# Lag-kernel and state-output products of a state-space mixer that alternate between the two halves of TensorE's rows

**Trace summary.** One profiled execution on the slowest core, in us unless ns is written; L12 is line 12 of the kernel. 1 busy time (PEld: TensorE's weight loads), 2 busy tenths in 40 slices (PEclk: granted clock), 3 DMA queues, 4 the chain that ended last, 5 costly groups with the idle time before them and its releaser, 6 DMA issues.

```text
span 1245.6 us, 18792 instructions
## 1 busy us (share of the span) xinstructions
PE 1199.0 (96%) x6336; PEld 1016.8 (82%) x6336; DVE 820.4 (66%) x1379; ACT 518.9 (42%) x975; POOL 431.0 (35%) x392
## 2 busy tenths in 40 slices
PE   7999999989999998999999999999999999999996
PEld 6998888878888886888788888888878888888875
DVE  5524473267888886575686888866588758555585
ACT  6513111247777774344242333332233336433531
POOL 0089331143555630000624686766464400000000
PEclk9999999999999998999999999999999999999998
DMA  9242343276566522123312566563643249955641
GB/s 347 86 102 84 137 109 114 102 208 188 137 151 152 118 61 68 51 80 124 110 68 93 211 228 236 187 234 129 225 152 126 93 151 349 337 198 182 213 149 68
DMA packets 82391, 191.72 MB, mean 154 GB/s; under 512 B 21478, under 2 KB 21526, under 8 KB 81164
## 3 DMA queue, kind: packets, MB, share of 16 engines
q1 hardware_dynamic: 70220, 148.06, 34.3%
q0 software_dynamic: 11824, 42.04, 12.8%
q10 hardware_dynamic: 288, 0.85, 0.2%
HBM read 133.41 MB, written 56.91 MB: 153 GB/s over the span
## 4 chain that ended last, share of the span: by engine, by line
PE 85%; DVE 6%; ACT 3%; issue 3%; DMA 3%; SPq 0%; DVEq 0%; POOL 0%; ACTq 0%
PE ps L2373 9%; PE ps L2374 9%; PE ps L2375 9%; PE ps L2318 7%; PE ps L2392 5%; PE ps L2394 5%; PE ps L2393 5%; PE ps L512 4%; PE ps L514 4%; PE ps L513 3%; PE ps L2227 3%; PE ps L2346 2%; PE ps L2348 2%; PE ps L2347 2%; PE ps L2208 2%
## 5 line engine op out<-in xcount | busy, mean ns | idle before, releaser
L2392 PE MATMUL ps<-dn_hi 128*128 128x512 f32 x308 | 121.0, 393 | 1.8 <-DVE dn_lo L1223 1.7
L2393 PE MATMUL ps<-dn_lo,dn_hi 128*128 128x512 f32 x308 | 120.5, 391 | 0.0
L2394 PE MATMUL ps<-dn_hi,dn_lo 128*128 128x512 f32 x308 | 120.4, 391 | 0.0
L2373 PE MATMUL ps<-t_hi,s_hi 128*128 128x512 f32 x304 | 118.4, 390 | 0.5 <-DVE s_lo L1223 0.5
L2374 PE MATMUL ps<-t_lo,s_hi 128*128 128x512 f32 x304 | 118.3, 389 | 0.0
L2375 PE MATMUL ps<-t_hi,s_lo 128*128 128x512 f32 x304 | 118.3, 389 | 0.0
L1157 ACT ACTIVATE dn_hi<-rw 128x1024 fp32r<-128x1024 f32 x77 | 81.1, 1059 | 86.3 <-DMA rw<-wd_scratch 34.0
L1223 DVE TENSOR_TENSOR ev<-ps,ev 128x512 f32<-128x512 f32 x133 | 89.3, 683 | 41.2 <-PE ps L2375 41.0
L1223 DVE TENSOR_TENSOR dn_lo<-rw,dn_hi 128x1024 fp32r<-128x1024 f32 x77 | 91.8, 1219 | 26.2 <-ACT dn_hi L1157 25.4
L1223 DVE TENSOR_TENSOR ptl<-ps,pth 128x512 fp32r<-128x512 f32 (+1 forms) x120 | 76.2, 636 | 26.0 <-ACT pth L1016 24.5
L1122 ACT ACTIVATE s_hi<-s_sum 128x512 fp32r<-128x512 f32 x72 | 44.5, 628 | 116.3 <-PE ps L2375 66.7
(11 more groups left out here) (306 smaller groups left out, 3102.2 us busy)
## 6 DMA issues: line engine op xcount, KB each, us to landing
rw<-hid_scratch SPq DMA_DIRECT2D x77, 256.0 KB, 3.8
op_f<-w_down POOLq DMA_DIRECT2D x11, 1024.0 KB, 6.9
wd_scratch<-op_f POOLq DMA_DIRECT2D x11, 1024.0 KB, 4.6
rw<-wd_scratch SPq DMA_DIRECT2D x44, 256.0 KB, 4.7
hid_scratch<-ol_f SPq DMA_DIRECT2D x10, 1024.0 KB, 5.1
w_raw<-w_stream SPq DMA_DIRECT2D x18, 512.0 KB, 4.0
raw_b<-w_stream SPq DMA_DIRECT2D x18, 512.0 KB, 6.3
rw<-w_down SPq DMA_DIRECT2D x33, 256.0 KB, 4.4
```

The source lines that it names most:

```text
L2373: pe.matmul(out, s_hi[:, j, k], x_hi[:, k, :], start=k == 0, stop=False)
L2392: pe.matmul(out, a_hi, b_hi, start=k == 0, stop=False)
L2393: pe.matmul(out, a_hi, b_lo, start=False, stop=False)
L2394: return pe.matmul(out, a_lo, b_hi, start=False, stop=k == KH - 1)
```

**Old kernel.**

| what | value |
|---|---|
| time, median of 3 (lowest to highest) | 1245.16 us (1244.22 to 1251.18) |
| profiled execution, span | 1245.6 us |
| TensorE busy (matmuls) | 1199.0 us, 96% |
| TensorE weight loads busy | 1016.8 us, 82% |
| VectorE, ScalarE, GpSimd busy | 820.4, 518.9, 431.0 us |
| TensorE's share of the chain that ended last | 85% |
| granted TensorE clock in the 40 slices | 9 tenths or more in 38 of them, 8 in the other two |

**Task.**

```python
ug = u.reshape(bsz, seq, SSM_GROUPS, SSM_GROUP)
x_re = jnp.einsum('bsgc,gpc->sbgp', ug, bbar_re)
x_im = jnp.einsum('bsgc,gpc->sbgp', ug, bbar_im)
...
_, _, h_re, h_im = lax.associative_scan(_complex_affine_combine, elems, axis=0)
y = (jnp.einsum('sbgp,gcp->bsgc', h_re, c_re)
     - jnp.einsum('sbgp,gcp->bsgc', h_im, c_im))
y = y.reshape(bsz, seq, SSM_WIDTH) + d_skip * u
g = jax.nn.gelu(y)
return g * jax.nn.sigmoid(g @ w_glu + b_glu)
```

**Change tried.** The lag-kernel loop runs over two pairs of banks, and inside a pair each product of an even group is followed by the same product of an odd group, which reads the other half of the rows and writes another bank. ScalarE takes the banks in the order 0, 2, 1, 3. The state-output loop, which did all even groups and then all odd ones, now alternates between an even and an odd group of the same index, real part and then imaginary part; their banks differ too. The products and their number are the same.

```diff
--- before.py
+++ after.py
@@ -964,8 +964,8 @@
                 act.wait_ge(s5_pe, S5_PE["mb_mm"] + a + 1)
                 ins = act.activation(mb[:, a // 2, 4 * (a % 2):4 * (a % 2) + 4, :], quarter(a), ACT.Copy)
             ins.then_inc(s5_act, 1)
-            for a in range(4):
-                act.wait_ge(s5_pe, S5_PE["kl_mm"] + a + 1)
+            for n, a in enumerate((0, 2, 1, 3)):
+                act.wait_ge(s5_pe, S5_PE["kl_mm"] + n + 1)
                 ins = act.activation(kl[0:CH, group_at(a, 0):group_at(a, 3) + 1:2, :],
                                      ps[0:CH, 4 + a, :].rearrange("p (g c) -> p g c", g=4), ACT.Copy)
             ins.then_inc(s5_act, 1)
@@ -2138,14 +2138,16 @@
                 last.then_inc(s5_pe, 1)
             pe.wait_ge(s5_act, S5_ACT["mb_out"] + 1)
             pe.wait_ge(s5_pool, S5_POOL["d_done"] + 1)
-            for a in range(4):
+            for a in range(2):
                 for b in range(4):
-                    g = group_at(a, b)
-                    r, j = slice(ST * (g % 2), ST * (g % 2 + 1)), g // 2
-                    out = ps[0:CH, 4 + a, b * P:(b + 1) * P]
-                    pe.matmul(out, bbar[r, 0, j, :], dre[r, j, 0:TS, :], start=True, stop=False)
-                    last = pe.matmul(out, bbar[r, 1, j, :], dim_[r, j, 0:TS, :], start=False, stop=True)
-                last.then_inc(s5_pe, 1)
+                    for n, (lhs, rhs) in enumerate(((bbar[:, 0], dre), (bbar[:, 1], dim_))):
+                        for bank in (a, a + 2):
+                            g = group_at(bank, b)
+                            r, j = slice(ST * (g % 2), ST * (g % 2 + 1)), g // 2
+                            last = pe.matmul(ps[0:CH, 4 + bank, b * P:(b + 1) * P], lhs[r, j, :], rhs[r, j, 0:TS, :],
+                                             start=n == 0, stop=n == 1)
+                            if b == 3 and n == 1:
+                                last.then_inc(s5_pe, 1)
             pe.wait_ge(s5_act, S5_ACT["kl_out"] + 1)
             for r in range(2):
                 for g in range(G):
@@ -2162,13 +2164,12 @@
 
             for g in range(G):
                 pe.matmul(y_out(g), ut[:, g, :], tz[:, g, :], start=bank_of(g)[1] == 0, stop=False)
-            for half_ in range(2):
-                r = slice(ST * half_, ST * (half_ + 1))
-                for j in range(NJ):
-                    out = y_out(2 * j + half_)
-                    pe.matmul(out, hs[r, 0, j, :], dre[r, j, 1:TS + 1, :], start=False, stop=False)
-                    last = pe.matmul(out, hs[r, 1, j, :], dim_[r, j, 1:TS + 1, :], start=False,
-                                     stop=bank_of(2 * j + half_)[1] == 3)
+            for j in range(NJ):
+                for n, table in enumerate((dre, dim_)):
+                    for half_ in range(2):
+                        r = slice(ST * half_, ST * (half_ + 1))
+                        last = pe.matmul(y_out(2 * j + half_), hs[r, n, j, :], table[r, j, 1:TS + 1, :], start=False,
+                                         stop=n == 1 and bank_of(2 * j + half_)[1] == 3)
             last.then_inc(s5_pe, 1)
             steps(pe, 8, 10, qk_step)
             pe.wait_ge(s5_act, S5_ACT["gelu_done"] + 1)
```

**Effect.** Run time went down by 0.61%.

The kernel takes 1238.63 us after the change, the median of 17 runs (1236.73 to 1242.68), and 1244.74 us before it, the median of 17 runs (1242.36 to 1251.18). The ratio is 0.9939 with a 95% interval of 0.9925 to 0.9954, a gain of 5.7 to 9.3 us; the medians themselves lie 6.11 us (0.49%) apart. The two profiled executions have spans of 1237.7 and 1245.6 us.

A forecast was written before the change was run, and what follows sets the result against it. The prediction took TensorE to bound the kernel where the change acts. Net gains of 2.7 us from the lag kernels and 3.0 us from the state outputs summed to 5.7 us, giving 1239.5 us, range 1236.5 to 1244.

The forecast's parts named there:

- That TensorE bounds this part and the gain travels to the end: State-space products: TensorE almost never waits, so a shorter queue there shortens the span; 5.7 us if all reaches the end.
- the two waits that the prediction named: TensorE waits for ScalarE's copies: 0.85 us ahead of the lag-kernel products and 0.68 us ahead of the input products.
- That passes in different halves of the rows overlap: Both stages: neighbours in the same half queue at 106 to 109 ns a pass; in different halves they overlap.
- The passes of the state outputs: State-output stage: 64 passes at 57 to 69 ns take 3.7 to 4.4 us for 7.0, gain say 3.0.
- the one place in the kernel before where the half changes: State outputs, 215.21 to 215.76 us: 8 passes take 0.55 us instead of 0.88, 69 ns a pass.
- The lag kernels: Lag-kernel stage: 64 passes at about 57 ns take 3.6 us for 6.8; with an extra tail copy, net gain 2.7.
- The rival, load-bound and stalling products at 120 ns a pass: State outputs: 128-column weights and two open accumulations stall passes; kernel about 1246 or 1252 us; slower by over 0.5%: 0.04.
- The total and the chances: Whole kernel: 1239.5 us, 5.7 us less; chances 0.36 faster by over 0.5%, 0.60 within 0.5%, 0.04 slower.

**Why the prediction was right in its mechanism and its range, and a little low in one term.**

**The main cause.** The kernel became faster, by 0.61% as the ratio is estimated (interval 0.46% to 0.75%) and by 6.11 us or 0.49% between the medians, because products over 64 states in one half of TensorE's rows now run side by side with products in the other half. The lag-kernel stage went from 7.41 to 4.81 us and the state-output stage from 7.00 to 3.77 us, 5.83 us together, with the same 64 recorded passes in each (two for a product) and a granted clock of 1.00 in both stages before and after. A kernel that alternates between banks as the change does, but within one half of the rows, took as long as before (ratio 1.0001, interval 0.9981 to 1.0021, state outputs 7.00 us). Each part alone shortens its own stage by what it does in the whole: 3.77 us for the state outputs and 4.82 us for the lag kernels.

**That TensorE bounds this part and the gain travels to the end.** Right as far as the attention, by the trace. From the product behind the state outputs to the attention 54.46 us passed before and after, and no wait of TensorE ahead of the attention grew other than the one at ScalarE's copies of the lag kernels. Besides the two waits that the prediction named there is a third in the state-space part, 0.8 us for ScalarE ahead of the gating products, and it is the same before and after. To the end of the kernel the gain is shown by the times alone, whose interval of 5.7 to 9.3 us holds the 5.83.

**That passes in different halves of the rows overlap.** Right. The Trainium skill, page "TensorE: Matmul & The Clock Gate", Part 3, says that products too small for the whole array can be addressed to different tiles of it and run concurrently. The trace agrees: a group of passes every 0.22 us holds four where it held two.

**The passes of the state outputs.** The prediction allowed 57 to 69 ns a pass, near the 59 ns of the input products at the lower end and with the one place in the kernel before where the half changes at the upper, and took 3.0 us as the gain. This is the term that was set too small, by 0.2 us: strictly alternating, 64 passes took 3.77 us to the start of the next product, about 59 ns each, and the gain is 3.23 us. The 69 ns belong to longer blocks: in a kernel where the halves change only every eight passes, 8 passes took 0.55 us in this stage, just as at that one place.

**The lag kernels.** Predicted were a gain of 3.2 us in the passes, 0.5 us given back to a second copy in the tail, and 2.7 us net. The stage gained 2.60 us, as the passes gained 3.07 us (from 6.77 to 3.70 us, first product to the start of ScalarE's last run of copies) and TensorE's wait at the end grew from 0.68 to 1.15 us, by 0.47. The mechanism was right, and the sizes to within 0.1 us.

**The rival, load-bound and stalling products at 120 ns a pass.** It did not happen: four loads of weights of 128 columns are recorded in 0.31 us beside the matmuls, and a pass took 59 ns.

**The total and the chances.** The prediction said 1239.5 us (1236.5 to 1244), 5.7 us less, and gave 0.60 to a change of less than half a per cent (6.2 us) and 0.36 to a larger gain. The sum was good: the stages gained 5.83 us. The kernel takes 1238.63 us, 0.9 us less than said, of which 0.4 us is the kernel before, which has a median of 1244.74 us in 17 runs where the first three had 1245.16. Which of the two classes came is not settled, since half a per cent lies in the interval; the estimate of the ratio, 0.61%, is in the less likely one, and the medians, 0.49%, in the likelier. What the prediction had too low is the term of the state outputs, by 0.2 us.

The distance between the 5.83 us of the stages and the 7.6 us of the estimated ratio stays open; the interval holds both. In the two profiled executions the largest differences outside the stages are 2.2 us in the down projection, where the kernel before was granted a clock of 0.91 for 20 us, and 0.8 us the other way, where GpSimd waited 6.22 us for a transfer instead of 5.45 and TensorE behind it 1.33 us instead of 0.49. The first did not come from the change: four other kernels took 211.1 to 211.3 us for the down projection, two of them with a lag-kernel stage as short as after the change, where the kernel before took 212.8. The second may: with only the lag kernels alternating the wait of TensorE was 1.19 us, but with both stages alternating in larger blocks, and the lag kernels as fast, it was 0.59. So it stays open too.

**What to carry to other kernels.**

Where products use only half of TensorE's rows, count in the timeline how many passes start every 0.22 us (two passes of 128 columns, one behind the other). Two groups that lie in different halves and write different banks can be put side by side by the order of the program alone, and the time of the passes falls to about half, here from 7.00 to 3.77 us. Alternate finely: four passes of one half and then four of the other still overlapped in full with weights of 16 columns, eight and eight with weights of 128 columns gave up 1.2 of the 3.2 us. Count what it costs that two banks finish at once, since one engine empties them: here TensorE waited 0.47 us longer for ScalarE.

**What the runs showed of the hardware that was not expected.**

By the recorded starts, TensorE began passes of one half ahead of passes of the other half that stand earlier in the program. In the kernel where the lag kernels alternate by two products and two, with the order real, imaginary (even group), real, imaginary (odd group), all four real passes had started 0.15 us in, ahead of the first imaginary one (at 153.98 us), and the passes took 55 ns each. The group of these products in the stretch from 153.7 to 153.98 us (count, least, median and longest duration in ns, first and last start):

```profile
L2147 PE MATMUL ps<-dre,bbar x4: 269/274/279, 153.8 to 153.9; 64*16 64x128 f32 x4
```

The Trainium skill, page "TensorE: Matmul & The Clock Gate", Part 3, states that matmuls keep strictly to the order of the program in start and end; the starts recorded here differ from that across the two halves, and in this case the measurement decides. This reach ahead has a limit, since blocks of eight passes in the state outputs did not overlap in full (4.96 us against 3.77); whether the length of the block or the width of the weights sets it was not separated.

The Trainium skill, page "TensorEngine Tiling (Array Packing)", section "Restrictions and Gotchas", says that different row tiles cannot access one PSUM bank at the same time. Every kernel here keeps the halves in banks of their own, so no run shows what happens otherwise, and it was not tried.

The clock can fall in the middle of dense work. In one execution, of the kernel with the state outputs alone alternating, a group of two passes went from 0.22 to 0.42 us at 156.4 us, 2.6 us behind a wait of 0.85 us that the other five profiled executions passed at the full clock. From 160 to 170 us the granted clock was 0.50, the lower of its two levels, and from 170 us it was full again. The stretch from the lag kernels to the state outputs took 6.25 us more than before, as much as the whole change brings, so two single executions cannot show a gain of this size; what shows it here is the timeline of the stages.
